# Where the second trunk's matrix products stand among the expert rows: five after a group of four and two after each other row, against eleven after a group and none elsewhere

## The edit

`late_matmuls(j)` gives how many products of the second trunk follow expert row j of a head. Rows 3, 7, 11 and 15 end a group of four. The sum over a group, 2 + 2 + 2 + 5 = 11, stays 11. `PLACE` is worked out from the same function, so the rows behind which ScalarE and VectorE take up results move with it.

```diff
 def late_matmuls(j):

-    return 5 if j % 4 == 3 else 2
+    return 11 if j % 4 == 3 else 0
```

## What the kernel has to compute

```python
# trunk: z = rmsnorm(h) @ w_in + b_in;  three gated branches;  h = h + merged @ w_out
def _peer_block(xb, w_q, sub_keys, u_tab, v_tab):
    q = (xb @ w_q).reshape(tb, PEER_HEADS, 2, PEER_HALF)
    s = jnp.einsum('thpc,pkc->thpk', q, sub_keys)
    ...                                   # two-stage top-16: experts, gate
    u = u_tab[experts]
    act = gelu(jnp.einsum('thkd,td->thk', u, xb))
    w = gate * act
    return jnp.einsum('thk,thkd->td', w, v_tab[experts])
```

## Where the time went without the edit

| | before |
|---|---|
| time, median of 3 runs | 1881.15 us (1880.84 to 1881.18) |
| the profiled execution | time 1880.53 us, span 1878.7 us |
| busy: TensorE / VectorE / GpSimd / ScalarE | 1477.3 / 1309.1 / 631.2 / 524.4 us |
| bytes moved | 676.63 MB, mean 360 GB/s |
| share of the expert fetches in the DMA engines' time | 75.0% |
| chain that ended last | DMA 43%, TensorE 38%, issue 8%, VectorE 6% |

### Its profile

How to read it: one execution, slowest core, us unless ns; L and a number is a source line. 1 busy time by engine, 2 the same in 40 slices (tenths; PEclk the granted TensorE clock), 3 DMA queues, 4 the chain that set the end, 5 groups by cost and what they waited for, 6 DMA issues and landing times.

```text
span 1878.7 us, 22312 instructions
## 1 busy us (share of the span) xinstructions
PE 1477.3 (79%) x7753; PEld 755.5 (40%) x7753; DVE 1309.1 (70%) x3373; ACT 524.4 (28%) x1276; POOL 631.2 (34%) x605
## 2 busy tenths in 40 slices
PE   8999999998888988888897897665555675565556
PEld 6887987884334434333342443111111111111112
DVE  7999694357766666666667667776777776777755
ACT  3121142033343344342223233321221121321212
POOL 1020030024434334333334344444344354444342
PEclk9999999999989999998979999767778897667777
DMA  6374374769999999999999999999999999999997
GB/s 256 115 141 162 134 172 159 238 253 419 419 389 419 417 418 417 419 417 420 418 395 414 420 420 420 419 421 419 406 422 419 411 406 421 421 422 415 413 422 297
DMA packets 112866, 676.63 MB, mean 360 GB/s; under 512 B 12817, under 2 KB 15329, under 8 KB 42609
## 3 DMA queue, kind: packets, MB, share of 16 engines
q0 software_dynamic: 80816, 577.23, 75.0%
q1 hardware_dynamic: 31216, 95.87, 14.4%
q10 hardware_dynamic: 720, 2.11, 0.7%
HBM read 665.79 MB, written 6.21 MB: 358 GB/s over the span
## 4 chain that ended last, share of the span: by engine, by line
DMA 43%; PE 38%; issue 8%; DVE 6%; POOL 2%; ACT 2%; SPq 0%; POOLq 0%; DVEq 0%; ACTq 0%
DMA upper<-in_peer_uv,upper 24%; DMA lower<-in_peer_uv,upper 18%; PE pair L1222 12%; PE pair L690 7%; PE pair L701 5%; PE pair L1068 4%; PE pair L811 3%; DVE upper L2176 2%; PE pair L1014 2%; ACT upper L1632 1%; POOL upper L666 1%; DVE lower L2176 1%; POOL lower L666 1%; PE pair L1217 1%; PE pair L747 1%
## 5 line engine op out<-in xcount | busy, mean ns | idle before, releaser
L1222 PE MATMUL pair<-upper 64*64 64x512 f32 x2416 | 392.0, 760 | 212.4 <-ACT upper L1632 212.2
L666 POOL DMA_INDIRECT upper<-in_peer_uv,upper x324 | 357.5, 1103 | 515.1 <-PE pair L1222 433.8
L666 POOL DMA_INDIRECT lower<-in_peer_uv,upper x220 | 236.7, 1076 | 462.0 <-PE pair L1222 293.0
L1222 PE MATMUL pair<-lower,upper 64*64 64x512 f32 x1632 | 265.5, 760 | 135.0 <-ACT upper L1632 135.0
L2176 DVE CUSTOM_DVE_ANT_0 upper<-upper 128x1024 f32<-128x1024 f32 x172 | 210.7, 1225 | 126.2 <-DMA upper<-in_peer_uv,upper 126.2
L2176 DVE CUSTOM_DVE_ANT_0 upper<-upper,lower 128x1024 f32<-128x1024 f32 x152 | 186.1, 1225 | 124.7 <-DMA upper<-in_peer_uv,upper 124.1
L1222 PEld LDWEIGHTS pair<-upper 64*64 64x64 f32 x2416 | 93.1, 166 | 418.4 <-ACT upper L1632 279.7
L1632 ACT ACTIVATE upper<-upper 128x64 f32<-128x64 f32 (+2 forms) x543 | 154.9, 337 | 308.7 <-DVE upper L2192 303.8
L1440 ACT ACTIVATE upper<-upper 128x4 f32<-128x4 f32 (+1 forms) x141 | 41.9, 297 | 634.7 <-DVE upper L2176 634.6
L1068 PE MATMUL pair<-lower 128*128 128x288 f32 x704 | 213.2, 433 | 4.9 <-ACT upper L1490 4.9
L2176 DVE CUSTOM_DVE_ANT_0 lower<-lower,upper 128x1024 f32<-128x1024 f32 x116 | 142.1, 1225 | 86.7 <-DMA lower<-in_peer_uv,upper 86.6
(11 more groups left out here) (434 smaller groups left out, 1695.8 us busy)
## 6 DMA issues: line engine op xcount, KB each, us to landing
lower<-in_w_in SPq DMA_DIRECT2D x64, 512.0 KB, 7.2
lower<-in_peer_q SPq DMA_DIRECT2D x28, 512.0 KB, 7.9
lower<-in_proj SPq DMA_DIRECT2D x48, 256.0 KB, 6.9
lower<-in_w_out SPq DMA_DIRECT2D x16, 512.0 KB, 6.3
upper<-in_peer_uv,upper POOLq DMA_INDIRECT x324, 12.8
upper<-in_cache_k SPq DMA_DIRECT2D x8, 512.0 KB, 4.7
upper<-in_cache_v SPq DMA_DIRECT2D x8, 512.0 KB, 4.5
lower<-in_peer_uv,upper POOLq DMA_INDIRECT x220, 12.7
```

Of the source, the lines that this page charges most:

```text
L666: pool.indirect_dma_start(row(g), None, a["peer_uv"], bass.IndirectOffsetOnAxis(ap=idx[:, n % 8, j:j + 1], axis=0)).then_inc(row_in[g % RI ...
L1222: mm = pe.matmul(acc[put, r, :], d[own, 0:64], v[own, h * 512:(h + 1) * 512], start=begun, stop=ended)
```

## On the chip

Run time went up by 0.54%.

The changed kernel takes 1891.89 us (median), against 1881.18 us for the kernel before in the same runs: 10.7 us slower, ratio 1.0054 with a 95% interval of 1.0041 to 1.0067. The profiled execution has a span of 1889.8 us. One of the five executions of the changed kernel took 7337.88 us; it is left out of the ratio, and no run shows what held it up.

A forecast was written before the change was run, and what follows sets the result against it. The prediction took the fetches as the bound (11.8 us a group), so TensorE's saving mostly bought nothing; counting on half of at most 7 to 8 us from thin-queue stretches, it forecast 1877.5 us, range 1870 to 1885.

The forecast's parts named there:

- That the fetches bound the stretch: From 700 to 800 us, DMA engines are full at 418 GB/s: 2.94 us a row, 11.8 us a group with the weights.
- That a group costs TensorE 9.8 us instead of 10.3, and that this buys little: Per group of four rows, half a microsecond of TensorE is saved inside an 11.8 us period set by fetches; mostly buys nothing.
- That about half of 7 to 8 us would come back where the queue runs thin: At 540 to 560 and 940 to 960 us with neighbours, earlier free slots return at most 7 to 8 us; half counted on.
- At 940 to 960 us: Second thin stretch, 385 GB/s at granted clock 0.77: some 1.6 us lost against 418 GB/s, which earlier free slots could help.
- The strongest way to the other side: Table load and activation delay each group's last two diagonals: net 0.2 us in some 55 groups, 1892 us; chance of slower 0.20.
- That the moved take-ups cost nothing but late diagonals: Results all taken up between a group's second and third row; only cost named: last two diagonals held up (1.28 + 0.50 us).

## Afterwards

### Why the prediction was wrong

It forecast 1877.5 us (1870 to 1885) and faster; the kernel took 1891.89 us. The main cause: with all eleven products behind a group, two jobs of the second trunk, the scores and the values of a late attention, end later in their group, so that ScalarE takes up their results one group later than before, behind that group's gelu, which needs four more fetched rows. TensorE waits for this inside its pieces of eleven products, 11.2 us at 531 us and 4.7 us at 591 us, with the v products that free the fetch ring standing behind the wait; from 540 to 550 us the fetches fell to 31 GB/s (349 before). Taking up the exponentials one row sooner gave 7.2 us of the 10.7 back, and copying the attention's values two rows sooner another 2.1 us, to 1882.56 us. So two terms of the sum failed: a gain of about 3.6 us that did not come, and these two waits, which the sum put at nothing and which cost most of 10.7 us.

- **That the fetches bound the stretch**: right. From 700 to 800 us both kernels move 418 GB/s.
- **That a group costs TensorE 9.8 us instead of 10.3, and that this buys little**: right. In the changed kernel the group that starts at 835.73 us ends its last product at 845.50: 9.77 us, with a gap of 0.34 us in it. TensorE is busy 41 us less over the whole run. With the new order from the fifth head on alone the time is 1881.15 us, ratio 1.0001: the saving is off the path. The group's lines:

```profile
835.73 1.95 PE L1222 MATMUL pair<-lower,upper 64*64 64x512 f32 x16 [0.52 <-ACT upper L1632]
838.02 1.95 PE L1222 MATMUL pair<-lower,upper 64*64 64x512 f32 x16 [0.34 <-ACT upper L1632]
839.90 5.60 PE L1068 MATMUL pair<-lower 128*128 128x288 f32 x22
```

- **That about half of 7 to 8 us would come back where the queue runs thin**: wrong; this is the gain that did not come. The prediction read the 384 GB/s from 540 to 560 us, beside a TensorE that was never idle, as TensorE being too slow for a while, which freer slots would mend. But in that kernel TensorE had stood still just before, 4.86 us at 529 us, waiting for the exponentials of the same attention (line 1490); the v products at 535.73 us stood behind that wait, and GpSimd waited 8.64 us for them, which thinned the queue. A full TensorE behind a standstill is catching up. Freeing a group's slots a few microseconds sooner doesn't touch such a wait; moving the row at which a result is taken up does, and the change moved it the wrong way, from row 10 to row 12, over a group's border. The kernel before:

```profile
533.54 2.26 PE L1068 MATMUL pair<-lower 128*128 128x288 f32 x4 [4.86 <-ACT upper L1490]
535.73 1.99 PE L1222 MATMUL pair<-lower,upper 64*64 64x512 f32 x8
...
538.55 1.06 POOL L666 DMA_INDIRECT lower<-in_peer_uv,upper  x1 [8.64 <-PE pair L1222]
```

- **At 940 to 960 us**, its other thin stretch, earlier slots brought nothing that lasted. In the stretches of 10 us from 920 to 1010 us the kernel before has its low rates at 950 and 980 us (359 and 361 GB/s); the kernel with the new order from the fifth head on has one at 950 us (306). The nine rates sum to 3628 and 3674, worth 46 x 10 us / 418 GB/s = 1.1 us, and 1140 to 1200 us gives as much back: 411 GB/s there against 419 is 60 us x 8 / 418 = 1.1 us. Both are read from one trace of each kernel, whose executions spread by 2 to 3.5 us.
- **The strongest way to the other side**, late diagonals at 0.2 us a group, named 1892 us: the time that was measured, by a mechanism that the runs do not bear out. The table load and the activation do stand between the second and third diagonal, but in the changed kernel's group at 835.73 us the gap that they leave is 0.34 us, and the group still ends in 9.77 us of a period of 11.8. The kernel that has this order from the fifth head on pays nothing for it.
- **That the moved take-ups cost nothing but late diagonals**: wrong, and this is the step that made the kernel slower. The prediction said that all results are now taken up between the second and third row of a group, and its sum has no term for TensorE waiting on one of them. It did not ask which results cross a group's border once `PLACE` moves; the row numbers show it without a run. A job that ends behind row 7 and is taken up "five rows later" lands at row 12, the first row of a group, and row 12 waits for four more fetched rows. The two waits that came of it are worth 9.3 of the 10.7 us, by the times of the kernels that take these results up sooner.

Open remains the last 1.6 us of the kernel with both results taken up sooner (its interval reaches down to 1.0000); its rate is still 260 GB/s from 540 to 550 us. TensorE's wait ahead of it, 4.1 us, is no longer than the 4.86 us of the kernel before, but GpSimd stands 11.30 us between two fetches there against 8.64 us before; no run took that apart.

### What to carry to other kernels

When work of two kinds shares an engine in one fixed order, look at the waits inside the filler before its sum: a filler piece that waits for a result which is made only after the next batch of the main work can hold up the main work by the whole gap between batches. A schedule that counts distances in rows ("taken up five rows later") hides that a step across a batch border can take far longer than one within a batch; redo those distances when the order changes. And read a stretch where an engine is full together with the stretch before it: after a standstill, full can mean catching up.

### What the runs showed of the hardware

The ring gave some reserve, and then none. In the changed kernel GpSimd waited 18.0 us between two issues (528.06 + 0.94 to 547.00 us), while the bytes missing from 530 to 550 us against 418 GB/s are (41 + 387) x 10 us, worth 10.2 us: by this estimate the fetches already in flight covered about 8 us of it. They kept 377 GB/s up to 540 us, and then the rate fell to 31.

TensorE's busy time in the profile changed with the cutting of its matmuls into pieces, which with the rows of the take-ups is all that the change touches: the same 7753 matmuls show 1477.3 us before and 1436.4 us after, at a lower mean granted clock (0.89 and 0.874). Two rows of v products in one piece show 1.95 us, one row alone 1.09; 22 trunk matmuls in one piece show 5.60 us, 0.25 each, four alone 1.24, 0.31 each.
